# Root broadcasts in one PSUM pair, later squares, conv buffers in the opposite order, and another split of the last segment, in an eight-core decoder step

### What does this kernel compute?

```python
def rmsnorm(x, g):
    y = xf * lax.rsqrt(jnp.mean(xf * xf, axis=-1, keepdims=True) + EPS)
    return y * g
...
h = rmsnorm(x, norm_mix[l]) * (1 + sc1) + sh1
if l % 2 == 0:
    a, xin, bg, cg = jnp.split(h @ w_in0[e], ...)
    ya, npool = pool_mixer(a, pool_prev[e], ...)       # means over the last 2, 4, 8, 16 rows
    yc, nconv = causal_dwconv(cg * xin, sconv_prev[e], sconv_w[e], sconv_b[e])   # width 3
    mix = jnp.concatenate([ya, bg * yc], axis=-1) @ w_out0[e]
else:
    u, v = jnp.split(jax.nn.gelu(h @ w_uv1[o]), 2, axis=-1)
    mix = (u * spatial_gating(rmsnorm(v, g_v1[o]), w_s1[o], b_s1[o])) @ w_out1[o]
x = x + g1 * mix
h = rmsnorm(x, norm_ffn[l]) * (1 + sc2) + sh2
up, nffn = causal_dwconv(h @ ffn_up[l], ffn_prev[l], ffn_conv_w[l], ffn_conv_b[l])
ga, va = jnp.split(up, 2, axis=-1)
x = x + g2 * ((jax.nn.gelu(ga) * va) @ ffn_down[l])
...
y = rmsnorm(x, norm_final)
```

### What was edited?

The broadcasts of the roots for both tiles of a stream go to one PSUM pair and are copied out by one activation (the sample columns still use pN). The second stream's norm starts after ten idle steps in place of six, and the background steps are spread by 20/17 in place of 10/9. In the first mixer unit all four main products of two pooling groups come first, and the sample products behind the copies. The ConvFFN takes its three buffers in the opposite order, and the short convolution the other Y buffer. The last 1024 columns are split into 512, 384 and 128 in place of 512, 256 and 256; the last sums come ahead of the leftover final multiplies, and the last eight results leave in two stores.

```diff
--- before.py
+++ after.py
@@ -447,7 +447,7 @@
         if mode["pass"] == 0:
             return
         n, c = BG["subs"][BG["stage"]], BG["calls"][BG["stage"]]
-        target = -(-n * BG["c"] * 10 // max(1, 9 * c))
+        target = -(-n * BG["c"] * 20 // max(1, 17 * c))
         while BG["done"] < target:
             if not bg_sub():
                 break
@@ -491,15 +491,23 @@
         tt(rs_t[:, c0:c0 + n], rs_t[:, c0:c0 + n], nh_t[:, 0:n], ALU.pow, [("rs", c0 // 4), "nh"], [("rs", c0 // 4)],
            eng="pool")
 
-    def bcast(ti):
-        for tb in range(4 if ti < 2 else 1):
-            c = ti * 4 + tb
-            gemm(pN[:, tb * 128:(tb + 1) * 128], [NK], [(rs_t[:, c:c + 1].to_broadcast([128, 128]), id_t[:, :])],
+    bc = {}
+
+    def bcast(st):
+        pr = bc["pr"] = newpair()
+        for c in range(9 if st.samp else 8):
+            if c < 8:
+                o, ok = PP[pr][:, c * 128:(c + 1) * 128], PK(pr, c // 4)
+            else:
+                o, ok = pN[:, 0:128], [NK]
+            gemm(o, ok, [(rs_t[:, c:c + 1].to_broadcast([128, 128]), id_t[:, :])],
                  [("rs", 0), ("rs", 1), ("rs", 2), "ident"])
 
-    def rcopy(ti):
-        n = 512 if ti < 2 else 128
-        act(rstd_t[:, ti * 512:ti * 512 + n], pN[:, 0:n], AF.Copy, [NK], [("rstd", ti)])
+    def rcopy(st):
+        pr = bc["pr"]
+        act(rstd_t[:, 0:1024], PP[pr][:, :], AF.Copy, PK(pr), [("rstd", 0), ("rstd", 1)])
+        if st.samp:
+            act(rstd_t[:, 1024:1152], pN[:, 0:128], AF.Copy, [NK], [("rstd", 2)])
 
     def rst(ti):
         return rstd_t[:, ti * 512:ti * 512 + (512 if ti < 2 else 128)]
@@ -548,12 +556,10 @@
         yield
         yield
         yield
-        for ti in range(nt):
-            bcast(ti)
-            yield
-            yield
-            rcopy(ti)
-            yield
+        bcast(st)
+        yield
+        rcopy(st)
+        yield
 
     def g_norm(st, which):
         yield from g_stats(st)
@@ -727,27 +733,36 @@
             else:
                 pcopy(E[ei][:, 0:15], cpool_t[:, g, :], [("cpool", g)], EK(ei, 0, 1))
 
-        pre_pr = {}
+        def P_open():
+            sl = slots["a"] = W.get(("in0", 0))
+            prs = [newpair(), newpair()]
+            for ti in range(2):
+                for g in range(2):
+                    h_main(st, sl, g, prs[g], (ti,))
+            for g in range(2):
+                act(E[g][:, 15:1039], PP[prs[g]][:, :], AF.Copy, PK(prs[g]), EK(g, 1, 2))
+            for g in range(2):
+                h_samp(st, sl, g, g * 128)
+            for g in range(2):
+                a, k = exts[g]
+                act(ap3(a, 23)[:, :, 15:23], v3(pS[:, g * 128:(g + 1) * 128]), AF.Copy, [SK], k)
+            W.free(sl)
 
         def P_S1(g):
             ei = g % 3
+            if st.i == 0 and g < 2:
+                if g == 0:
+                    P_open()
+                return
             if g % 2 == 0:
                 slots["a"] = W.get(("in0", g // 2))
             sl = slots["a"]
-            opening = st.i == 0 and g < 2
-            if opening and g == 0:
-                for g_ in range(2):
-                    pre_pr[g_] = newpair()
-                    h_main(st, sl, g_, pre_pr[g_], (0,))
-            pr = pre_pr[g] if opening else newpair()
-            if opening:
-                h_main(st, sl, g % 2, pr, (1,))
+            pr = newpair()
             if st.samp:
                 h_samp(st, sl, g % 2)
                 a, k = exts[g % 2]
                 act(ap3(a, 23)[:, :, 15:23], v3(pS[:, 0:128]), AF.Copy, [SK], k)
-            if not opening:
-                h_main(st, sl, g % 2, pr, mid=pump)
+            h_main(st, sl, g % 2, pr, mid=pump)
             if g % 2 == 1:
                 W.free(sl)
             act(E[ei][:, 15:1039], PP[pr][:, :], AF.Copy, PK(pr), EK(ei, 1, 2))
@@ -849,7 +864,7 @@
             pump()
 
         def C_S2(i):
-            ei, yi = (i + 1) % 2, i % 2
+            ei, yi = (i + 1) % 2, (i + 1) % 2
             bgt, bgk = bgs[i % 2]
             wb = P_SCW + i * 3
             n = st.cw
@@ -1043,7 +1058,7 @@
         slot_n = lambda j: NR + j - 20 if last and j >= 20 else (base + j) % NR
 
         def ub(j, c):
-            return (2 * j + (0 if c == 1 else 1)) % 3
+            return 2 - (2 * j + (0 if c == 1 else 1)) % 3
 
         def cc_of(j, c):
             return j if c == 0 else 22 + j
@@ -1159,7 +1174,7 @@
             W.tick()
         slots = [W.get(("down", l, 2, mp)) for mp in range(4)]
         js = [slot_n(j) for j in range(THIRD[2], 22)]
-        segs = ((0, 512), (512, 256), (768, 256))
+        segs = ((0, 512), (512, 384), (896, 128))
         fq = []
         half = [0]
 
@@ -1217,11 +1232,16 @@
                     seg_bcast(si - 1)
                 if m >= 6 or si == 2:
                     fin_pop(1)
-        fin_pop(8)
         seg_sums(2)
         fin_pop(8)
         seg_bcast(2)
-        fin_pop(99)
+        o, ks = stage_slot(2)
+        o3 = o.rearrange("p (k n) -> p k n", n=128)
+        for hh in range(2):
+            for k, c0, n, rs_ap, rkeys in fq[hh * 4:hh * 4 + 4]:
+                stt(o3[:, k, :], xseg(st, k, c0, n), par(P_NFIN + k), rs_ap, ALU.mult, ALU.mult,
+                    xK(st, k, 1) + rkeys + ["par"], [ks[hh]] + (ks[2:] if hh == 0 else []))
+            store(yp_d[:, hh * 4:hh * 4 + 4, 1920:2048], o3[:, hh * 4:hh * 4 + 4, :], [ks[hh]])
 
     def load_x(st, ti, reads=()):
         load(st.x[:, ti, :, :], xp_d[2 * st.i + ti], [("x", st.i, k, ti) for k in range(8)], reads)
@@ -1264,9 +1284,8 @@
         for ti in range(3):
             sums(A_, ti)
         rstd_pow(0, 9)
-        for ti in range(3):
-            bcast(ti)
-            rcopy(ti)
+        bcast(A_)
+        rcopy(A_)
         for g in ada[2:]:
             run(g)
             W.tick()
@@ -1275,7 +1294,7 @@
         run(g_apply(A_, 2, 0))
         for ti in range(2):
             load_x(B_, ti, [("mod", 15)])
-        bg_stage("m0A", [], [g_idle(6)] + norm_gens(B_, 0) + ada_gens(0, 8, 12), True)
+        bg_stage("m0A", [], [g_idle(10)] + norm_gens(B_, 0) + ada_gens(0, 8, 12), True)
         mixer0(A_)
         bg_end()
         bg_stage("m0B", ada_gens(0, 12, 20), norm_gens(A_, 1), False)
```

### Where does the old version spend its time?

One profiled execution on the slowest core, in us unless ns is written; L12 is line 12 of the kernel. 1 busy time (PEld: TensorE's weight loads), 2 busy tenths in 40 slices (PEclk: granted clock), 3 DMA queues, 4 the chain that ended last, 5 costly groups with the idle time before them and its releaser, 6 DMA issues.

```text
span 1589.2 us, 26366 instructions; the slowest of 8 cores (1572.6 to 1589.2 us)
## 1 busy us (share of the span) xinstructions
PE 1438.0 (90%) x9142; PEld 757.4 (48%) x9294; DVE 1028.2 (65%) x1026; ACT 800.6 (50%) x986; POOL 288.7 (18%) x676
## 2 busy tenths in 40 slices
PE   1578799699999999999898999999999999999896
PEld 1334444354554545454355666554454544444345
DVE  0545536666769776857954524565857977677886
ACT  2344133545646563846553624445746654665462
POOL 2101202121111122222212110111212111221220
PEclk9989999899999999999998999999999999999998
DMA  9925943597645758544433542545454554444633
GB/s 218 224 51 85 162 87 55 100 162 128 120 81 98 126 105 147 88 72 70 78 63 65 97 85 51 93 76 103 91 91 86 90 91 73 80 78 92 155 50 107
DMA packets 69543, 157.97 MB, mean 99 GB/s; under 512 B 8226, under 2 KB 35362, under 8 KB 68900
## 3 DMA queue, kind: packets, MB, share of 16 engines
q0 software_dynamic: 33984, 120.34, 46.2%
q1 hardware_dynamic: 35428, 35.93, 7.6%
HBM read 258.71 MB, written 17.85 MB: 174 GB/s over the span
## 4 chain that ended last, share of the span: by engine, by line
PE 71%; DVE 8%; ACT 7%; DMA 7%; issue 5%; POOL 1%; DVEq 0%; ACTq 0%; POOLq 0%; SPq 0%
PE pp L379 64%; PE pS L379 4%; DVE Y L400 4%; PE pN L379 3%; ACT Y L397 2%; DMA wsl<-w_ada 2%; ACT ha L397 2%; ACT E L397 2%; DMA E<-stf 1%; DVE bg L400 1%; ACT hb L397 1%; DMA E<-sts 1%; DMA o_pool_s<-R 1%; DVE R L404 1%; DVE xb L400 1%
## 5 line engine op out<-in xcount | busy, mean ns | idle before, releaser
L400 DVE SCALAR_TENSOR_TENSOR Y<-E,par_t,Y 128x1184 f32<-128x1184 f32 (+1 forms) x368 | 501.9, 1366 | 285.1 <-ACT Y L397 258.3
L379 PE MATMUL pp<-ha,wsl 128*128 128x512 bf16 (+1 forms) x1782 | 425.1, 386 | 14.1 <-DVE xa L400 4.2
L379 PE MATMUL pp<-R,wsl 128*128 128x512 bf16 (+1 forms) x1879 | 417.5, 375 | 3.2 <-DVE xb L400 0.4
L379 PE MATMUL pp<-hb,wsl 128*128 128x512 bf16 x1750 | 398.1, 384 | 13.2 <-DVE xb L400 9.5
L397 ACT ACTIVATE E<-pp 128x1024 f32<-128x1024 f32 x192 | 196.3, 1023 | 327.3 <-PE pp L379 314.7
L379 PEld LDWEIGHTS pp<-R,wsl 128*128 128x128 bf16 x1928 | 186.9, 98 | 210.5 <-issue 3.2
L379 PEld LDWEIGHTS pp<-hb,wsl 128*128 128x128 bf16 x1792 | 176.0, 99 | 225.3 <-issue 23.3
L379 PEld LDWEIGHTS pp<-ha,wsl 128*128 128x128 bf16 x1840 | 178.5, 100 | 208.7 <-issue 31.4
L397 ACT ACTIVATE Y<-E,par_t 128x1184 f32<-128x1184 f32 (+1 forms) x184 | 240.3, 1307 | 36.6 <-DVE R L404 19.5
L404 DVE TENSOR_TENSOR R<-Y 128x1184 bf16<-128x1184 f32 (+1 forms) x86 | 112.1, 1304 | 5.3 <-ACT Y L397 4.9
L397 ACT ACTIVATE Y<-Y 128x1184 f32<-128x1184 f32 (+1 forms) x88 | 97.7, 1110 | 17.7 <-DVE Y L400 17.6
(11 more groups left out here) (107 smaller groups left out, 991.1 us busy)
## 6 DMA issues: line engine op xcount, KB each, us to landing
wsl<-ffn_up POOLq DMA_DIRECT2D x88, 512.0 KB, 5.9
wsl<-w_ada POOLq DMA_DIRECT2D x48, 512.0 KB, 8.5
wsl<-ffn_down POOLq DMA_DIRECT2D x32, 448.0 KB, 5.2
wsl<-w_in POOLq DMA_DIRECT2D x16, 512.0 KB, 9.8
wsl<-w_out POOLq DMA_DIRECT2D x16, 512.0 KB, 7.5
wsl<-ffn_down POOLq DMA_DIRECT2D x16, 512.0 KB, 5.7
wsl<-w_uv POOLq DMA_DIRECT2D x16, 512.0 KB, 5.9
E<-stf SPq DMA_DIRECT2D x88, 80.0 KB, 3.8
```

Of the source, the lines that this page charges most:

```text
L379: add("pe", lambda e, l=l, r=r, i=i: e.matmul(out_ap, lhsT=l, rhs=r, start=(start and i == 0), stop=(stop and i == n - 1)), reads=rk, writ ...
L400: add("dve", lambda e: e.scalar_tensor_tensor(out=out, in0=in0, scalar=scalar, in1=in1, op0=op0, op1=op1), reads=reads, writes=writes)
```

### How fast was the old version?

| | before |
|---|---|
| median of 3 runs | 1591.8 us (1586.43 to 1769.05) |
| the profiled execution | 1590.76 us |
| its span, slowest core | 1589.2 us (cores: 1572.6 to 1589.2) |
| TensorE matmuls busy | 1438.0 us, 90% |
| VectorE busy | 1028.2 us, 65% |
| ScalarE busy | 800.6 us, 50% |
| GpSimd busy | 288.7 us, 18% |
| mean granted TensorE clock | 0.970 |

### What was predicted before the run?

TensorE was taken to bound the kernel (90% of the span), so only its waits could be won. The terms 8.5 + 4 + 1 + 2 = 15.5 us, off 1591.8 us, gave about 1577 us, range 1566 to 1590.

### Faster or slower?

The kernel now needs 1.1% less time.

The changed kernel took 1573.15 us (median of 6 runs, 1570.03 at best), against 1590.84 us for the kernel before, measured with it. The ratio is 0.9892, with a 95% interval of 0.9872 to 0.9913: about 17 us or 1.1% less, which is within 2%. In some executions of either kernel the cores of one die or of both show a lower granted clock and the time is longer (1812.89 us at most here); ratios, intervals and comparisons of stages leave these out.

What follows compares the result with a forecast made beforehand.

Steps and rivals of the forecast that it cites:

- the wait at the entry of the first ConvFFN: Entry of the first ConvFFN: matmuls behind the gap run at half the granted clock, counted as 1.5 us.
- in the background norms I count 1 us: Background norms: one round of broadcasts in place of three removes waits for rstd copies, 4.6 us over the kernel; counted 1 us.
- The later squares: Opening: ten idle steps put the second stream's eight squares behind the pooling copies, removing TensorE's 4.19 us wait; counted 4 us.
- The conv buffers: Entry of the first ConvFFN: opposite buffer order frees the first buffer about 9 us earlier; 7 us plus 1.5 for clock, 8.5 us.
- The opening: Opening: fewer broadcast waits (1.5 us) and earlier mains fall in front of the 11.6 us pooling-history reload wait; counted nothing.
- The end: End of kernel: leftover multiplies fill VectorE's 2.47 us wait and the last segment has 128 columns; counted 2 us.
- The slower side, a stolen PSUM pair in each norm: Eight background norms: broadcasts take a PSUM pair out of turn, next main waits 4.7 us; costs 38 us, 1614 us or more.

### Why the forecast time held although its largest term did not

**The time.** The forecast was 1577 us, from a sum of 15.5 us; measured were 1573 us and about 17 us. The sum came out close with two terms too large and one far too small, so its closeness is partly luck.

**The main cause.** The gain hangs on the number of background steps that the broadcasts of a norm take: two in place of nine (stream A) or six (stream B). With the broadcasts kept in their one PSUM pair and idle steps added up to the old number, the kernel took 1587.23 us, a ratio of 1.0001 to the kernel before: all 17 us gone. With the broadcasts through pN again in three rounds, but in two steps, it took 1574.84 us, a ratio of 0.9921. The program spreads a stage's steps evenly over its calls, so idle steps behind them pull the others forward. With the old number of steps twelve squares in a row (6.33 us of ScalarE) stand ahead of a pooling copy where the changed kernel has four (2.17 us), and TensorE waits 7.42 us for that copy in place of 3.27. At the end of the second mixer stage the wait for ScalarE's copy is 5.15 us in place of 1.79, and that stage is 117.4 us long in place of 111.8.

**Waits and clock.** The waits are only part of what the order of the steps decides. Before the change the second mixer stage took 117.0 us in the mean of the cores, after it 111.0; 3.0 us of that are waits of TensorE and 2.9 are matmuls that took less time, at a granted clock of 0.949 in place of 0.930. The forecast counted the clock only behind the wait at the entry of the first ConvFFN (1.5 us). No run changed the clock alone, so which wait brought it down in each place stays open.

**The term that was far too small: "in the background norms I count 1 us".** It valued the broadcasts by the waits they end themselves (4.6 us for the copies of the roots over the kernel; it put 1.5 us of that in the opening, where the trace of the slowest core has 2.2). What they did to the order of all other steps was not in the sum. Put back alone, they cost the whole gain (1586.93 and 1590.38 us, two runs).

**The terms do not add.** The new broadcasts alone brought 5.6 us (1581.59 us, ratio 0.9965), everything but them brought nothing, and all together 17 us. Later squares and fewer steps act on the same queue: each decides whether a square stands ahead of a copy.

**The later squares, forecast 4 us.** The size was fair where the change is undone: with six idle steps and the old spreading put back, together, 4.7 us were lost by the medians and 7.6 by the ratios (0.9940 against 0.9892), and the wait on one core went from 3.27 to 5.35 us. The mechanism was right in part. The forecast had the wait of 4.19 us vanish; it moved some 6 us back, to 95 us, behind four squares in place of eight, and still took 3.27 us.

**The conv buffers, forecast 8.5 us, were over-valued.** Put back alone, they cost 3 to 5 us, and the stretch before the first ConvFFN copy grew from 8.8 to 11.9 us. The step that failed here is the landing: the forecast took it that a load issued some 9 us earlier lands as much earlier. It was issued at 277.00 in place of 284.8 us on one core, but right behind three weight loads of 512 KB, and took up to 6.5 us in place of 2.8 to land. TensorE's wait there fell from 10.32 to 5.60 us on that core.

**The opening, forecast nothing, was right.** The first copy of pooling rows came 3.4 us earlier, and 2.2 us of it were lost again in the next stretch, in front of the pooling history's reload, where TensorE's wait grew from 11.6 to 14.3 us.

**The end, forecast 2 us, brought none.** With the old end the kernel took 1569.83 us, ratio 0.9891, no worse than with the new one. The gap of 2.47 us on VectorE was filled, as forecast, but by six leftover multiplies of 0.60 us on 384 columns, where the old split left seven at 256 columns that were done before the root of the last sums; from that root to the last multiply it took 6.63 us in place of 6.03.

**The slower side, a stolen PSUM pair in each norm, did not come.** The forecast feared that each broadcast, taking one of three PSUM pairs out of turn, would make the next matmul wait 4.7 us for a residual. The waits for residuals of stream B fell, from 9.9 to 4.4 us on the slowest cores. In the ConvFFN of B, layer 0, they are 2.2 us in the mean of the cores, and 3.8 with the pair kept and the old number of steps, so they seem to hang on the steps too. The place in PSUM itself is worth little: the kernel with three rounds through pN in two steps lies 1.7 us above the changed kernel by the medians and 4.6 by the ratios, with overlapping intervals.

### What carries over to other kernels?

Where small tasks are spread over a main loop by their number, the number is part of the schedule: adding or dropping an idle step moves all others, and a change must be judged by what stands ahead of the critical copies in each in-order queue, not by the waits of the task itself. Such parts have to be tried together, and undone one at a time, since alone they may show a third of their worth or nothing. A load that is issued earlier gains only as much as the traffic it falls into lets it.

### What did the runs show of the hardware?

On core 5 a load of 80 KB took 1.9 to 2.8 us to land when it was issued 14 us behind the last of three weight loads of 512 KB each, and up to 6.5 us (10.1 on core 3) when it was issued 3 us behind them. TensorE's granted clock is half of the full one in some stretches that follow long waits: on core 5 of the kernel before it was 0.50 from 80 to 90 us, where TensorE was busy for 1.85 us of the 10, and 1.00 again from 100 us on. The same stage differs between cores that run the same code: the stretch from the first to the last short-conv copy of stream A took 31.5 us on some cores and 34.7 to 37.4 on others in one execution of the kernel before. On cores 0 and 4 (36.7 and 37.4 us) TensorE waits 2.3 and 2.9 us for the short-conv buffer in that stretch, and on cores 1 and 5 (31.6 and 31.5 us) it does not. Why it was these cores was not tried.
